# Samples' one-hot stages spread through the prompt's pass of a two-layer transformer step

**Profile.** The page is one execution under the profiler, slowest core; times in us unless marked ns, Lnnn a source line. Parts: engine busy times, 40 slices in busy tenths (PEclk is TensorE's granted clock), DMA queues, the critical chain, the costliest instruction groups (busy, mean ns, idle before and its releaser), DMA issues.

```text
span 2995.9 us, 42940 instructions
## 1 busy us (share of the span) xinstructions
PE 2574.5 (86%) x14564; PEld 2024.3 (68%) x14564; DVE 2261.6 (75%) x4297; ACT 1270.2 (42%) x2320; POOL 1287.1 (43%) x970
## 2 busy tenths in 40 slices
PE   5898789747999999999979889882679999999997
PEld 2566654336888888888856667431578888888886
DVE  3154566587899999999954546558869999999998
ACT  2233322146455555555523334111645555555554
POOL 3444620057444444444355364201754444444442
PEclk9999899879999999999989999996999999999998
DMA  8954457756999999999865533873579999999995
GB/s 262 293 182 148 143 188 265 240 168 208 363 372 372 379 372 374 364 378 370 306 222 210 183 127 136 266 237 112 166 278 371 368 371 358 380 360 370 357 371 209
DMA packets 263388, 838.55 MB, mean 280 GB/s; under 512 B 35104, under 2 KB 106464, under 8 KB 226144
## 3 DMA queue, kind: packets, MB, share of 16 engines
q1 hardware_dynamic: 185856, 564.74, 53.5%
q0 software_dynamic: 73728, 268.47, 22.3%
q10 hardware_dynamic: 3680, 3.98, 0.4%
HBM read 800.90 MB, written 35.75 MB: 279 GB/s over the span
## 4 chain that ended last, share of the span: by engine, by line
issue 38%; DVE 30%; DMA 11%; POOL 10%; DVEq 6%; ACT 2%; PE 2%; POOLq 1%; ACTq 0%; SPq 0%
DMA raw<-in_experts 10%; POOL wlo L735 9%; DVE wlo L2093 9%; DVE u L1857 7%; DVEq L2141 5%; DVE u L1690 4%; DVE u L2113 4%; DVE u L2129 4%; ACT whi L1085 1%; PE acc L1232 1%; DVEq L2119 1%; DVE u L2116 1%; PE aux L1582 0%; DVE u L1802 0%; DMA gmat<-u 0%
## 5 line engine op out<-in xcount | busy, mean ns | idle before, releaser
L741 POOL DMA_INDIRECT u<-in_u_rows,rowid x256 | 476.9, 1863 | 884.3 <-DVE u L1857 704.8
L2093 DVE TENSOR_TENSOR wlo<-raw,whi 128x1024 fp32r<-128x1024 f32 x512 | 624.6, 1221 | 102.3 <-ACT whi L1085 67.1
L1596 PE MATMUL aux<-lt_hi,whi 128*128 128x256 f32 x2048 | 604.4, 295 | 63.6 <-DVE wlo L2093 61.7
L1085 ACT ACTIVATE whi<-raw 128x1024 fp32r<-128x1024 f32 x512 | 536.6, 1049 | 133.6 <-DMA raw<-in_experts 132.7
L1596 PE MATMUL aux<-lt_hi,wlo 128*128 128x256 f32 x2048 | 581.3, 284 | 0.0
L1596 PE MATMUL aux<-lt_lo,whi 128*128 128x256 f32 x2048 | 581.0, 284 | 0.0
L735 POOL TENSOR_TENSOR wlo<-raw,whi 128x1024 fp32r<-128x1024 f32 x144 | 350.7, 2444 | 372.8 <-ACT whi L905 372.8
L1596 PEld LDWEIGHTS aux<-lt_hi,whi 128*128 128x128 f32 x2048 | 392.9, 192 | 139.9 <-DVE wlo L2093 122.1
L1608 PE MATMUL acc<-whi,bt_hi 128*128 128x512 f32 x1024 | 403.6, 394 | 4.8 <-DVE bt_lo L2138 4.8
L1608 PE MATMUL acc<-wlo,bt_hi 128*128 128x512 f32 x1024 | 403.2, 394 | 0.0
L1608 PE MATMUL acc<-whi,bt_lo 128*128 128x512 f32 x1024 | 399.5, 390 | 0.0
(11 more groups left out here) (214 smaller groups left out, 3756.8 us busy)
## 6 DMA issues: line engine op xcount, KB each, us to landing
raw<-in_experts SPq DMA_DIRECT2D x256, 1024.0 KB
u<-in_w_ada SPq DMA_DIRECT2D x64, 512.0 KB, 4.9
gmat<-u SPq DMA_DIRECT2D x32, 896.0 KB, 4.7
z<-gmat SPq DMA_DIRECT2D x28, 1024.0 KB, 8.5
raw<-in_w_gate SPq DMA_DIRECT2D x24, 1024.0 KB, 7.0
raw<-in_w_gate SPq DMA_DIRECT2D x48, 512.0 KB, 4.5
raw<-in_w_ada SPq DMA_DIRECT2D x32, 512.0 KB, 6.3
raw<-in_w_in SPq DMA_DIRECT2D x16, 1024.0 KB, 5.7
```

The costliest lines, as they stand in the source:

```text
L741: pool.indirect_dma_start(UROWS[:, j % UBUF, :], None, a["u_rows"], bass.IndirectOffsetOnAxis(ap=ROWID[:, j:j + 1], axis=0))\
L1085: act.activation(whi[:, i % SLOTS], raw[:, i % SLOTS], ACT.Copy).then_inc(expert_hi, 1)
L1596: mm = pe.matmul(b[:, 0:TS], w[:, slot, c * P:(c + 1) * P], x[:, c, :], start=(c == 0 and i == 0), stop=(c == KC - 1 and i == 2))
L2093: dve.tensor_tensor(wlo[:, i % SLOTS], raw[:, i % SLOTS], whi[:, i % SLOTS].bitcast(F32), ALU.subtract)\
```

**Old kernel.**

| what | value |
|---|---|
| median of 3 runs | 3008.49 us (3007.09 to 3011.88) |
| profiled execution's own time | 2997.78 us |
| its span in the trace | 2995.9 us |
| TensorE busy | 2574.5 us (86%) |
| VectorE busy | 2261.6 us (75%) |
| ScalarE busy | 1270.2 us (42%) |
| GpSimd busy | 1287.1 us (43%) |
| HBM read / written | 800.90 / 35.75 MB |

**Reference program.**

```python
def peer_ffn(h, peer_wq, peer_keys, peer_u, peer_v):
    q = (h @ peer_wq).reshape(B, L, PEER_HEADS, 2, PEER_D_KEY // 2)
    s = jnp.einsum('blhpc,hpnc->blhpn', q, peer_keys)
    sv, si = lax.top_k(s, PEER_TOPK)
    cand = sv[..., 0, :, None] + sv[..., 1, None, :]          # reshaped to 256
    cid = si[..., 0, :, None] * PEER_N_KEYS + si[..., 1, None, :]
    top, pos = lax.top_k(cand, PEER_TOPK)
    eid = jnp.take_along_axis(cid, pos, axis=-1)
    g = jax.nn.softmax(top, axis=-1)
    ...                                                       # per block of 128 tokens:
    act = jax.nn.gelu(jnp.einsum('tkd,td->tk', peer_u[ee], hh))
    return jnp.einsum('tk,tkd->td', gg * act, peer_v[ee])

def trunk_layer(x, cvec, ...):
    shift1, scale1, gate1, shift2, scale2, gate2 = adaln(cvec, w_ada, b_ada)
    h = rmsnorm(x, g_attn) * (1 + scale1) + shift1
    zf, zq, zk, zv, zp = jnp.split(h @ w_in, IN_SPLITS, axis=-1)
    ...                                                       # Fourier, attention and pooling branches
    gf, ga, gp = jnp.split(jax.nn.sigmoid(h @ w_gate + b_gate), 3, axis=-1)
    x = x + gate1 * ((gf * branch_f + ga * branch_a + gp * branch_p) @ w_out)
    h2 = rmsnorm(x, g_ffn) * (1 + scale2) + shift2
    return x + gate2 * peer_ffn(h2, peer_wq, peer_keys, peer_u, peer_v), state
```

**Modification.** The samples' routing is finished first on VectorE in the prompt's pass. Its sixteen stages are no longer a loop of their own: each has a unit of the prompt's pass (from U_GA to U_Q + 15) before which TensorE multiplies it, and its store follows the load five units later. The head that went straight to GCH goes through `gmat` like the rest; groups 0 and 1 are loaded before the sweep. Besides, in the samples' pass: the attention's loads come after the last of w_in, the mask is added to the bias later, merges move half a unit or behind the first columns, and the sixth modulation part (5) moves from U_GA to the turn before and in the query projection, with five slots instead of four.

```diff
+STAGE_UNIT = [U_GA, U_GA + 2, U_GA + 4, U_GA + 6, U_WA, U_WA + 2, U_OUT, U_OUT + 2, U_OUT + 4, U_OUT + 6,
+              U_Q, U_Q + 2, U_Q + 5, U_Q + 8, U_Q + 12, U_Q + 15]
+STORE_BEHIND = 5
-BY_POOL = (0, 3, 4, 7)
-BY_ACT = (2, 6)
+BY_POOL = (0, 3)
+BY_DVE = 1
+BY_ACT = 2
-for _p, _u in ((2, U_IN + KC), (3, U_GF), (4, U_GP), (5, U_GA)):
+for _p, _u in ((2, U_IN + KC), (3, U_GF), (4, U_GP)):
...
+TURN_PARTS = 5
+for _k in range(TURN_PARTS, KC):
+    ADA_AT[U_Q + 4 + _k - TURN_PARTS] = (5, _k)
...
 SyncE
+                def store_stage(i):
+                    s, at = i % 2, slice(i * GT, (i + 1) * GT)
+                    sp.wait_ge(stage_ready, l * NSTG + i + 1)
+                    sp.dma_start(gmat...[:, :, at, :], STG[s]...).then_inc(stage_stored[s], 16)
...
                         sp.dma_start(raw[:, u % SLOTS, :], v[:, i, n0:n0 + UW]).then_inc(raw_landed[u % SLOTS], 16)
+                        if u - STORE_BEHIND in STAGE_AT:
+                            store_stage(STAGE_AT[u - STORE_BEHIND])
...
+                for s in range(2):
+                    sp.wait_ge(stage_stored[s], (l + 1) * (8 * NSTG))
+                for g in range(2):
+                    group(g, g, None)
                 for q in range(2, 4):
...
-                with sp.Fori(0, NSTG // 2) as g:
...
 GpSimd
+                pool.wait_ge(selt_ready, l + 1)
+                for i in range(NSTG):
+                    for n in BY_POOL:
+                        if i:
+                            pool.wait_ge(aux_done, AUX_USE["g", l, 4 * (i - 1) + n] + 1)
+                        for j in range(4 * n, 4 * n + 4):
+                            t = i * GT + j
+                            x = pool.tensor_scalar(HOT2[:, j, :], iota[:], SELT[:, 1, t:t + 1], None, ALU.is_equal)
+                        x.then_inc(hot2_ready, 1)
...
-                with pool.Fori(0, TS // (2 * GT)) as g:
...
 ScalarE
+                def hot_act(i):
...
+                    act.activation(HOT2[:, 4 * BY_ACT:4 * BY_ACT + 4, :], FAR[:], ACT.Relu, bias=one[:], scale=-1.0).then_inc(hot3_ready, 1)
+                def stage(u):
+                    i = STAGE_AT[u]
+                    s = i % 2
+                    if i >= 2:
+                        act.wait_ge(stage_stored[s], l * (8 * NSTG) + 16 * (i // 2))
+                    for n in range(4):
+                        use = AUX_USE["g", l, 4 * i + n]
+                        act.wait_ge(aux_done, use + 1)
+                        act.activation(STG[s]..., aux[use % 2]..., ACT.Copy).then_inc(aux_free["a"], 1)
+                    act.drain().then_inc(stage_ready, 1)
+                    if i + 1 < NSTG:
+                        hot_act(i + 1)
...
 TensorE
+                def stage(u):
+                    i = STAGE_AT[u]
+                    for n in range(4):
+                        b = bank("g", l, 4 * i + n)
+                        if n == 0:
+                            pe.wait_ge(hot1_ready, l * NSTG + i + 1)
+                        if n == BY_ACT:
+                            pe.wait_ge(hot3_ready, l * NSTG + i + 1)
+                        if n in BY_POOL:
+                            pe.wait_ge(hot2_ready, (l * NSTG + i) * len(BY_POOL) + BY_POOL.index(n) + 1)
+                        for j in range(4):
+                            mm = pe.matmul(b[:, j * P:(j + 1) * P], HOT1[:, i % 2, 4 * n + j, :], HOT2[:, 4 * n + j, :], start=True, stop=True)
+                        mm.then_inc(aux_done, 1)
...
-                gate_columns(1)
+                for k in range(TURN_PARTS):
+                    part_conditioned(5, k)
...
+                stage(U_OUT)
                 pe.wait_ge(m_ready_p, l + 1)
...
+                stage(U_Q)
                 pe.wait_ge(xn_ready_p, l * 2 + 2)
...
 VectorE
+                def stage(i):
+                    if i >= 2:
+                        dve.wait_ge(aux_done, AUX_USE["g", l, 4 * (i - 2) + 3] + 1)
+                    for j in range(GT):
+                        t = i * GT + j
+                        dve.tensor_scalar(HOT1[:, i % 2, j, :], iota[:], SELT[:, 0, t:t + 1], SELT[:, 2, t:t + 1], ALU.is_equal, ALU.mult)
+                    at = 4 * BY_DVE
+                    if i:
+                        dve.wait_ge(aux_done, AUX_USE["g", l, 4 * (i - 1) + BY_DVE] + 1)
+                    dve.tensor_tensor(HOT2[:, at:at + 4, :], ..., ALU.is_equal)
+                    dve.drain().then_inc(hot1_ready, 1)
                 top_keys(0, 1)
                 chosen(0)
                 indexed(0)
+                top_keys(1, 1)
+                chosen(1)
+                indexed(1)
                 scores_softmax(0)
                 gate_prompt(0, "gf")
                 scores_softmax(1)
+                gates(0)
                 probabilities_prompt(0)
                 probabilities_prompt(1)
+                gates(1)
                 merge_prompt(0, "wf")
-                top_keys(1, 1)
+                selection(0)
+                selection(1).then_inc(selt_ready, 1)
+                stage(0)
                 gate_prompt(1, "gp")
+                stage(1)
                 merge_prompt(1, "wp")
-                chosen(1)
+                stage(2)
+                stage(3)
+                stage(4)
                 gate_prompt(2, "ga")
+                stage(5)
+                stage(6)
                 merge_prompt(2, "wa")
-                indexed(1)
+                stage(7)
+                stage(8)
+                stage(9)
+                stage(10)
...
                 normalise_prompt(2 * l + 1)
-                for t in range(NB):
-                    gates(t)
+                for i in range(11, NSTG):
+                    stage(i)
...
-                with dve.Fori(0, TS // (2 * GT)) as g:
```

More of the change, by code:

```diff
@@ L80 @@
 ADA_AT = {}
-for _p, _u in ((2, U_IN + KC), (3, U_GF), (4, U_GP), (5, U_GA)):
+for _p, _u in ((2, U_IN + KC), (3, U_GF), (4, U_GP)):
     for _k in range(KC):
         ADA_AT[_u + _k] = (_p, _k)
-ADA_ORDER = sorted(ADA_AT)
-MODS_AT = {U_GF + 3: ("ada", 2), U_GF + 6: ("gate", 0), U_GP + 3: ("ada", 3), U_GA + 3: ("ada", 4), U_WA + 2: ("ada", 5)}
+TURN_PARTS = 5
+for _k in range(TURN_PARTS, KC):
+    ADA_AT[U_Q + 4 + _k - TURN_PARTS] = (5, _k)
+ADA_ORDER = [ADA_AT[_u] for _u in sorted(ADA_AT) if _u < U_OUT] + [(5, _k) for _k in range(KC)]
+TURN_LOADS = {U_OUT: (0, 1), U_OUT + 2: (2, 3), U_OUT + 4: (4,)}
+MODS_AT = {U_GF + 3: ("ada", 2), U_GF + 6: ("gate", 0), U_GP + 3: ("ada", 3), U_GA + 3: ("ada", 4)}
 EARLY = 2
-ADA_SLOTS = 4
+ADA_SLOTS = 5
 STEPS = HEADS * NB
@@ L122 @@
 NSTG = TS // GT
+TURN_SEL = {U_GP + 7: 0, U_WP: 1}
+STAGE_UNIT = [U_GA, U_GA + 2, U_GA + 4, U_GA + 6, U_WA, U_WA + 2, U_OUT, U_OUT + 2, U_OUT + 4, U_OUT + 6,
+              U_Q, U_Q + 2, U_Q + 5, U_Q + 8, U_Q + 12, U_Q + 15]
+STAGE_AT = {u: i for i, u in enumerate(STAGE_UNIT)}
+STORE_BEHIND = 5
+ROOT_BEHIND = STAGE_AT[U_Q]
+assert len(STAGE_UNIT) == NSTG
 def _bank_tables():
@@ L149, in _bank_tables @@
                 passed((s, l, name), blocks, "a" if name in BY_ACT_PASSES else "v", name == "out")
-                if s == "s" and u0 in ADA_AT:
+                if s == "s" and u0 in ADA_AT and ADA_AT[u0][1] == 0:
                     modulated(l, ADA_AT[u0][:1])
+                if s == "s" and name == "out":
+                    modulated(l, (5,))
         if l + 1 < DEPTH:
@@ L175, in _bank_tables @@
         small("v", *[("ms", l, k) for k in range(KC)])
+        small("v", *[("h2s", l, k) for k in range(KC)])
+        small("a", *[("qs", l, j) for j in range(2)])
+        small("v", ("ada", l, 5))
+        small("a", *[("qs", l, j) for j in range(2, 4)])
         small("v", ("gate", l, 1))
-        small("v", *[("h2s", l, k) for k in range(KC)])
-        small("a", *[("qs", l, j) for j in range(4)])
         small("a", *[("ss", l, 0, t, q) for t in range(NB) for q in range(2)])
@@ L182, in _bank_tables @@
         small("a", *[("hp", l, g) for g in range(2)])
-        for u in sorted(BESIDE_P):
-            small("v" if BESIDE_P[u][0] == "s" else "a", ("bp", l) + BESIDE_P[u])
+        def stage(u):
+            if u in STAGE_AT:
+                small("a", *[("g", l, 4 * STAGE_AT[u] + n) for n in range(4)])
+        for u in range(U_GF, U_OUT):
+            if u in TURN_SEL:
+                small("v", ("it", l, TURN_SEL[u]))
+            stage(u)
+            if u in BESIDE_P:
+                small("v" if BESIDE_P[u][0] == "s" else "a", ("bp", l) + BESIDE_P[u])
+        stage(U_OUT)
         small("a", *[("mp", l, g) for g in range(2)])
+        for u in range(U_OUT + 1, U_Q + 1):
+            stage(u)
         small("a", *[("h2p", l, g) for g in range(2)])
+        for u in range(U_Q + 1, U_Q + KC):
+            stage(u)
         small("a", *[("h2a", l, g) for g in range(2)])
-        small("a", ("qp", l, 0), ("qp", l, 1), ("sp", l, 0), ("sp", l, 1), ("qp", l, 2), ("qp", l, 3), ("sp", l, 2), ("sp", l, 3))
+        for u in range(U_Q + KC, U_PEER):
+            stage(u)
+            if u in QUERY_P:
```

(161 more changed lines are left out.)

105 lines of the change are left out of this document (37 added, 68 removed).

**Outcome.** Change in run time: -2.5%.

The changed kernel takes 2939.97 us (median of 3 runs, 2922.77 to 2941.02) against 3008.49; the ratio is 0.9752, with a 95% interval of 0.9716 to 0.9788, so 64 to 85 us less. The forecast was 108 us less; the measured median lies 5 us inside the upper end of its range.

A forecast was written before the change was run, and what follows sets the result against it. TensorE (prompt's pass) and VectorE (samples' one-hot loop) were taken to bound each layer in turn. Moving the loop saves 45 us a layer, 90 in both, the samples' pass moves 18: 3008 - 108 = 2900 us, range 2860 to 2945.

The forecast's parts named there:

- work moved, not removed: Samples' one-hot loop and reload, about 115 us a layer on the path, move ahead of the prompt's routing; 45 us a layer saved.
- start of the sweep: Layer 0 of the kernel before: first key weighted at about 745 us, then 10 us more waiting for experts.
- the moves in the samples' pass: Samples' pass: merges, attention loads and a modulation part moved into gaps, estimated at 9 us a layer, 18 in all.
- TensorE nearly bounds the prompt's pass: Prompt's pass: TensorE nearly saturated, busy 19.74 of 20 us at the start of the pass.
- 16 stages add 61 us of products: Prompt's pass: one stage's 16 products take 3.8 us on TensorE, so 16 stages add 61 us.
- filled gaps give back 8: Prompt's pass: gaps that the stages' products fill take off perhaps 8 us.
- handovers cost 15: Prompt's pass: waits between engines put back some 15 us.
- one real gap: Prompt's pass in the kernel before: TensorE has one real gap, about 5 us, before the query projection.
- 49 for the routing: After the prompt's pass: the prompt's routing takes its 49 us.
- 15 for splitting the first experts and refilling the buffers: Before the sweep: splitting the first experts and filling the ring again take some 15 us.
- handovers between engines: Prompt's pass, rival: sixteen handovers stall each stage 7 us more, 112 a layer; near 3120 us; chance of slower 0.03.
- start near 700: Layer 0 of the changed kernel: the sweep starts near 700 us instead of 745.

**Why the time fell by 2.5%, and what the forecast mis-sized.**

**The main cause: work moved, not removed.** Before, the routing weights of the samples were built in a loop of their own between the prompt's routing and the sweep; from the routing's end to the first key took 119.4 and 118.9 us in the two layers. With the loop's sixteen stages inside the prompt's pass it took 9.9 and 8.3. But the pass grew from 165.0 and 166.7 us to 239.6 and 242.6, so that about 75 of 110 us a layer came back. With 2.4 us a layer from the prompt's routing, and 2.0 us from the samples' pass in layer 0 (0.1 in layer 1), the sweep began 39.2 us earlier in layer 0, and 37.2 us earlier in layer 1, counted from that layer's first product: 76 us in both. That fits the measured ratio of 0.9752, whose interval is 64 to 85 us. The forecast was 108 us. Of the 32 us between them, 18 are a misread start of the sweep and some 16 the moves in the samples' pass, both below; the rest of the sum came out right within 3 us.

**The pass: right in mechanism and nearly in size.** The forecast held that TensorE nearly bounds the prompt's pass, that 16 stages add 61 us of products to it, that filled gaps give back 8 and handovers cost 15, in sum 68. Measured in layer 0: products 63.1 us, idle time up by 11.6 (from 16.5 to 28.1), in sum 74.6 of longer pass. The idle time of 7.3 us before two of the prompt's transposes was filled by stages and fell to 0.3. The forecast read one real gap in the pass before, of about 5 us; there was a second of about that size near its start, TensorE's wait for w_in, which lies ahead of the first stage and stayed (5.8 us before, 6.2 after). The largest new wait, 7.6 us in layer 0 and 10.0 in layer 1, comes from the other half of the change: VectorE finishes the samples' routing first, so the prompt's attention scores are read later and TensorE stands before the pooling product. That the pass came out 6.6 and 7.9 us longer than the 68 didn't show in the total, by luck: from the pass's end to the first key the forecast allowed 64 us (49 for the routing, counted from 2.8 us ahead of the pass's last product, and 15 for splitting the first experts and refilling the buffers), and it took 53.4 and 51.8.

**TensorE as the limit: right, but with a second one close behind.** With three quarters of the stages' products left out the pass shrank by only 6 us (to 233.3 and 236.2), and ScalarE's waits for stores grew from 12.0 to 17.1 us in layer 0. With a quarter of VectorE's first-key one-hots the pass stayed (242.3 and 241.9 us), with each store issued two loads earlier it stayed too (241.3 and 238.8). Only with fewer products and earlier stores together did it fall, to 216.4 and 216.2, and ScalarE's waits for stores to 0.9. The forecast named handovers between engines as its strongest rival (7 us a stage, 112 a layer); with TensorE's idle time up by 11.6 and 10.8 us a layer they are not what the changed kernel pays; but two staging buffers, each freed by a store that takes about 8 us to land, would hold the pass almost as long if TensorE were faster.

**The start of the sweep before: misread.** The forecast took 745 us, after what it read as the reload of a group of weights, as the first key's start. The first key was weighted at 736.1: what landed near 745 was the loop's last store to `gmat`, which the next expert loads wait for, but the first two groups of weights went straight to their buffers and needed no reload. That made the gain 9 us a layer too large. From 736.1 the same sum (start near 700) gives 36 us a layer, and 39.2 and 37.2 were measured. In the changed kernel the first key came at 696.9, 9.9 us behind the routing's end.

**The moves in the samples' pass: mis-sized.** The forecast gave merges, attention loads and the modulation part 9 us a layer. They were estimated from no row. The samples' products, from the first to the last, take 338.6 instead of 340.6 us in layer 0 and 342.6 instead of 342.7 in layer 1, and a run with these moves alone was 2 to 13 us faster in all, against 18 forecast. Runs with the same samples' pass differ by up to 4 us in either layer, so the trace shows no gain from the moves; whether they gain more than the 2 us stays open. No wait was shown that the moves would end.

**The sweeps of the two profiles: not the change's doing, as far as the runs show.** They are 11.4 and 9.0 us longer in the profile of the changed kernel, which made the profiles differ by 57.7 us only. A run with the loop and the sweep of before, and only the samples' pass changed, had sweeps of 770.8 and 777.0 us where the profile of before had 759.0 and 774.1, and five runs with the changed kernel's sweep spread over 765.2 to 775.7 and 771.4 to 783.1 us. One part of such a difference is real in principle: with the first expert loads moved behind the loop in the kernel before, the launch was 0.25 to 0.64% longer, and the first four keys took 5.8 to 9.6 us more a layer. In the changed kernel the first four keys took 25.3 and 27.2 us, no more than the 25.9 and 30.5 before. What makes the rest of a sweep drift was not tried.

**What to carry to other kernels.**

Work that moves out of a stage of its own into another stage costs there what the limiting engine pays for it: price it by that engine's busy time (256 products, 63 us), and the idle time of the others is free, as long as none of them comes late for a step of that engine (here the pooling product waited 7.6 us for VectorE). A run that lightens the suspected engine and gains little doesn't clear that engine, as long as the trace shows a new wait of the same size: lighten both, and each alone, before a verdict. And take the start of a stage from the first instruction that does its work, not from a transfer that looks like its last input.

**What the runs showed of the hardware.**

Where TensorE got gaps it also got slower. With a quarter of the products the granted clock in the pass of layer 0 was 0.88 instead of 0.96, and the same 288 records of the prompt's units were busy for 146.5 us instead of 139.1; with the stores earlier the gaps shrank, the clock was 0.93 and the units took 140.3. So 7 of the 35.5 us that the lighter stages freed were lost to the clock. One record tells it more plainly than the mean: at the full clock it takes 592 ns (median), at half the clock 1061, and 18 of the 288 ran at half in the changed kernel, 36 with a quarter of the products. The Trainium skill, "TensorE: Matmul & The Clock Gate", section "What's actually happening", says that the gate has two levels, 1.2 and 2.4 GHz, and that activity lifts it to the upper one; the trace agrees as to the levels: in no run does the granted clock have a value other than 0.5 and 1, and a mean of 0.88 is a mix of the two. The changed kernel's windows show either alone, the upper (2.4 GHz) among the stages, the lower (1.2 GHz) in the prompt's routing, where TensorE is busy for 11.5 of 20 us:

```profile
560.00:580.00 20.00, 20.00 (x108) 13.74 (x106) 11.34 (x36) 12.76 (x27) 14.47 (x24) 1.00 1.02 286
...
660.00:680.00 20.00, 11.53 (x92) 2.83 (x88) 18.93 (x79) 6.17 (x12) 0.00 (x0) 0.50 0.92 326
```

The stores write 512 bytes at a time (16 tokens of 8 keys in float32), and 1 MB of them landed in 8.2 us (median), the reload of 1 MB of the same matrix in 8.5. The 8.2 us aren't what such a store takes by itself: issued two loads earlier it landed in 5.7 (with three quarters of the products gone besides, in 8.4), and in the loop of the kernel before 896 KB in the same pieces landed in 4.7. What makes the difference was not tried. The Trainium skill, "DMA: Bandwidth & Descriptors", section "Specifications", gives 512 bytes as the least for full rate; that these stores land no later than the reload fits it, and no run here tried a smaller piece.
